# Latent attention in head pairs, with the value matrix stationary in column halves of TensorE

## What was changed

The latent attention is written anew for pairs of heads, 48 pairs in a layer. For each block of 128 keys the values of one head, 128x64, become stationary, and the transposed probabilities, 128x128, move. The even head's product goes to partitions 0 to 63 of the output, the odd head's to 64 to 127, and the two alternate, block by block. The result is transposed (value width by queries), so VectorE copies it to SBUF (`lift`), TensorE turns it back with one transpose (`back`), and VectorE normalises it by pairs. The column of ones is no longer used: each exponential piece also writes its sum (`accum_out`), and VectorE adds the three sums of a head. The probabilities have a buffer for each head of a pair and for two pairs. The transposes and value products of the pair before stand between the score chunks of the present pair, in the order shown. The copies of the transposed blocks are divided anew, five of each pair's ten on ScalarE. The loop over queries is unrolled, and the `hold` increments are gone from this stage. The loads of queries and the stores of the output, left out below, are unchanged but for that.

```diff
 def phase_latent_attention(core, l, keys):
-    nc, d, hold = core.nc, core.dram, core.hold
+    nc, d = core.nc, core.dram
     n_keys = PAST + LAT
-    tiles = [(i * P, P) for i in range(n_keys // P)]
-    groups = -(-len(tiles) // 4)
+    n_tiles = n_keys // P
     chunks = [(c, min(c + CHUNK, n_keys)) for c in range(0, n_keys, CHUNK)]
     pieces = [(0, 1024), (1024, 2048), (2048, n_keys)]
     halves = [(0, 1536), (1536, n_keys)]
+    groups = [range(g, min(g + 4, n_tiles)) for g in range(0, n_tiles, 4)]
+    n_groups = len(groups)
+    HP = N_MLA // 2
+    pairs = [(t, hp) for t in range(NQ) for hp in range(HP)]
+    n_pairs = len(pairs)
     with ExitStack() as mem:
-        qT = mem.enter_context(nc.sbuf_tensor("t_qT", [MLA_D, 2, N_MLA, P], F32))
-        part = mem.enter_context(nc.sbuf_tensor("t_part", [P, 2, 2], F32))
-        at = Attention(core, mem, "t", 5, n_keys, len(pieces))
-        ident_in, part_done = core.sem("t_ident_in"), core.sem("t_part_done")
+        def sb(name, shape):
+            return mem.enter_context(nc.sbuf_tensor(name, shape, F32))
+        ident = sb("t_ident", [P, P])
+        qT = sb("t_qT", [MLA_D, 2, N_MLA, P])
+        part = sb("t_part", [P, 2, 2])
+        top = sb("t_top", [P, 2])
+        psum_of = sb("t_sums", [P, 2, 2, 3])
+        total = sb("t_total", [P, 2])
+        rsum = sb("t_rsum", [P, 2, 2])
+        probs = sb("t_probs", [P, 2, 2, n_keys])
+        probsT = sb("t_probsT", [P, 2, n_tiles, P])
+        oT = sb("t_oT", [P, P])
+        out = sb("t_out", [P, 2, N_MLA, HD])
+        ps_s = mem.enter_context(nc.psum_tensor("t_ps_s", [P, 5 * CHUNK], F32))
+        ps_t = [mem.enter_context(nc.psum_tensor(f"t_ps_t{e}", [P, 4, P], F32)) for e in range(2)]
+        ps_o = mem.enter_context(nc.psum_tensor("t_ps_o", [P, 2, 2 * P], F32))
+        ident_in = core.sem("t_ident_in")
+        q_in = [core.sem(f"t_q{p}_in") for p in range(2)]
+        out_sent = [core.sem(f"t_out{p}_sent") for p in range(2)]
+        score_done, max_done, exp_done = (core.sem(f"t_{n}") for n in ("score_done", "max_done", "exp_done"))
+        turn_done = [core.sem(f"t_turn{e}_done") for e in range(2)]
+        turn_moved = [core.sem(f"t_turn{e}_moved") for e in range(2)]
+        value_done, o_moved, back_done, out_done = (core.sem(f"t_{n}") for n in ("value_done", "o_moved", "back_done", "out_done"))
         with nc.Block() as block:
...
             @block.scalar
             def _(act):
-                def exp(u):
-                    act.wait_ge(at.max_done, u.n + 1)
-                    hold(act, "act")
-                    for lo, hi in pieces:
-                        nc.scalar.activation(at.probs[:, u.p, lo:hi], at.ps_s[:, lo:hi], ACT.Exp,
-                                             bias=at.stat[:, u.p:u.p + 1]).then_inc(at.exp_done, 1)
-
-                def move(u):
-                    at.to_sbuf(act, "act", lambda o, i: nc.scalar.activation(o, i, ACT.Copy), u, 0, groups, tiles)
-
-                def body(pair, before):
-                    for u, last in units_of(pair, before):
-                        if last:
-                            move(last)
-                        exp(u)
-                move(Unit(over_queries(act, body), UNITS - 1))
+                def exp(i, e):
+                    u = 2 * i + e
+                    act.wait_ge(max_done, u + 1)
+                    for c, (lo, hi) in enumerate(pieces):
+                        nc.scalar.activation(probs[:, i % 2, e, lo:hi], ps_s[:, lo:hi], ACT.Exp, bias=top[:, e:e + 1],
+                                             accum_out=psum_of[:, i % 2, e, c:c + 1]).then_inc(exp_done, 1)
+                def move(j, g, e):
+                    n = len(groups[g])
+                    act.wait_ge(turn_done[e], j * n_groups + g + 1)
+                    nc.scalar.activation(probsT[:, e, 4 * g:4 * g + n, :], ps_t[e][:, 0:n, :], ACT.Copy).then_inc(turn_moved[e], 1)
+                for i in range(n_pairs + 1):
+                    j = i - 1
+                    if j >= 0:
+                        move(j, 0, 0)
+                        move(j, 0, 1)
+                        move(j, 1, 0)
+                    if i < n_pairs:
+                        exp(i, 0)
+                    if j >= 0:
+                        move(j, 3, 0)
+                        move(j, 3, 1)
+                    if i < n_pairs:
+                        exp(i, 1)
             @block.vector
             def _(dve):
-                def maximum(u):
-                    for i, (lo, hi) in enumerate(halves):
-                        dve.wait_ge(at.score_done, u.n * 2 + (i + 1))
-                        hold(dve, "dve")
-                        nc.vector.tensor_reduce(part[:, u.p, i:i + 1], at.ps_s[:, lo:hi], AX, ALU.max)
+                def maximum(i, e):
+                    u = 2 * i + e
+                    for c, (lo, hi) in enumerate(halves):
+                        dve.wait_ge(score_done, u * 2 + c + 1)
+                        nc.vector.tensor_reduce(part[:, e, c:c + 1], ps_s[:, lo:hi], AX, ALU.max)
+                    if u > 1:
+                        dve.wait_ge(exp_done, 3 * (u - 1))
                     dve.drain()
-                    nc.vector.tensor_reduce(at.stat[:, u.p:u.p + 1], part[:, u.p, :], AX, ALU.max, negate=True)\
-                        .then_inc(at.max_done, 1)
-
-                def move(u):
-                    for g in range(1, groups):
-                        at.to_sbuf(dve, "dve", nc.vector.tensor_copy, u, g, groups, tiles)
-
-                def body(pair, before):
-                    for u, last in units_of(pair, before):
-                        maximum(u)
-                        if last:
-                            move(last)
-                            if u.h == 0:
-                                at.normalise(dve, last.q)
-                last = over_queries(dve, body)
-                move(Unit(last, UNITS - 1))
-                at.normalise(dve, last)
+                    nc.vector.tensor_reduce(top[:, e:e + 1], part[:, e, :], AX, ALU.max, negate=True).then_inc(max_done, 1)
+                def move(j, g, e):
+                    n = len(groups[g])
+                    dve.wait_ge(turn_done[e], j * n_groups + g + 1)
+                    nc.vector.tensor_copy(probsT[:, e, 4 * g:4 * g + n, :], ps_t[e][:, 0:n, :]).then_inc(turn_moved[e], 1)
+                def lift(j):
+                    dve.wait_ge(value_done, j + 1)
+                    nc.vector.tensor_copy(oT[:, :], ps_o[:, 0, 0:P]).then_inc(o_moved, 1)
+                def invert(j):
+                    dve.wait_ge(exp_done, 6 * (j + 1))
+                    nc.vector.tensor_reduce(total[:, :], psum_of[:, j % 2, :, :], AX, ALU.add)
+                    dve.drain()
+                    nc.vector.reciprocal(rsum[:, j % 2, :], total[:, :])
+                def normalise(j):
+                    t, hp = pairs[j]
+                    dve.wait_ge(back_done, j + 1)
+                    if t > 1 and hp == 0:
+                        dve.wait_ge(out_sent[t % 2], 16 * (t // 2))
+                    nc.vector.tensor_tensor(out[:, t % 2, 2 * hp:2 * hp + 2, :], ps_o[:, 0, P:2 * P].rearrange("p (h e) -> p h e", e=HD),
+                                            rsum[:, j % 2, :].unsqueeze(2).broadcast_to([P, 2, HD]), ALU.mult).then_inc(out_done, 1)
+                for i in range(n_pairs + 2):
+                    j, o = i - 1, i - 2
+                    if o >= 0:
+                        lift(o)
+                        normalise(o)
+                    if i < n_pairs:
+                        maximum(i, 0)
+                    if 0 <= j < n_pairs:
+                        move(j, 1, 1)
+                        move(j, 2, 0)
+                        move(j, 2, 1)
+                        invert(j)
+                    if i < n_pairs:
+                        maximum(i, 1)
+                    if 0 <= j < n_pairs:
+                        move(j, 4, 0)
+                        move(j, 4, 1)
             @block.tensor
             def _(pe):
-                def score(u):
-                    q = u.q
-                    if u.h == 0:
-                        pe.wait_ge(at.q_in[q.p], same_parity(q, 16) + 16)
-                        hold(pe, "pe")
-                    for c, (lo, hi) in enumerate(chunks):
-                        if not u.first and c in (0, 2, 4):
-
-                            pe.wait_ge(at.exp_done, u.n * 3 - 2 + c // 2)
-                            hold(pe, "pe")
-                        mm = nc.tensor.matmul(at.ps_s[:, lo:hi], qT[:, q.p, u.h, :], keys.kT[:, u.h, lo:hi], start=True, stop=True)
-                        if c in (2, 4):
-                            mm.then_inc(at.score_done, 1)
-
-                def values(u):
-                    at.turn_and_multiply(pe, u, u.first, tiles, groups, lambda k: keys.v[:, k, u.h, :])
-
-                def body(pair, before):
-                    for u, last in units_of(pair, before):
```

(110 more changed lines are left out.)

## What the kernel has to compute

```python
def blocked_attention(q, k, v, scale):      # q: 2048 queries, k and v: 256 + 2048 keys
    ...
    def one(qi):                            # 128 queries
        s = jnp.einsum('bqhd,bkhd->bhqk', qi, k).astype(jnp.float32) * scale
        p = jax.nn.softmax(s, -1).astype(v.dtype)
        return jnp.einsum('bhqk,bkhd->bqhd', p, v)
...
    km, vm = mla_kv(ckv_n, krope, l, P, True)         # 6 heads, key width 96, value width 64
    kc, vc = mla_kv(ckv_ctx, krope_ctx, l, P, False)
    o_m = blocked_attention(qm, jnp.concatenate([kc, km], 1), jnp.concatenate([vc, vm], 1), MLA_SCALE)
```

## Baseline

| what | value |
|---|---|
| median of 3 runs | 7756.72 us (7752.94 to 7758.02) |
| profiled execution | 7757.32 us, its span 7755.9 us |
| TensorE busy (matmul) | 6498.4 us, 84% of the span |
| TensorE weight loads | 4406.9 us |
| VectorE busy | 3202.0 us, 41% |
| ScalarE busy | 1867.6 us, 24% |
| mean granted TensorE clock | 0.931 |

### Profiler output for the unedited kernel

The page is one execution under the profiler, slowest core; times in us unless marked ns, Lnnn a source line. Parts: engine busy times, 40 slices in busy tenths (PEclk is TensorE's granted clock), DMA queues, the critical chain, the costliest instruction groups (busy, mean ns, idle before and its releaser), DMA issues. The chain is left out here.

```text
span 7755.9 us, 141180 instructions
## 1 busy us (share of the span) xinstructions
PE 6498.4 (84%) x56924; PEld 4406.9 (57%) x56924; DVE 3202.0 (41%) x5454; ACT 1867.6 (24%) x3312; POOL 656.8 (8%) x644
## 2 busy tenths in 40 slices
PE   6999969955876799998989999699288659999989
PEld 1444448853663577676434444588266536767754
DVE  0233344453445354444313333444344444545433
ACT  0111123322332222222111111233033322222221
POOL 0000024330000000000000000343200000000000
PEclk9999979987997899999999999899699879999999
DMA  7111122222001000001431111222400010000023
GB/s 258 46 53 54 44 77 72 73 72 65 13 21 38 22 9 9 9 9 47 143 126 46 50 54 48 85 71 65 113 11 13 25 43 10 9 9 9 9 92 122
DMA packets 357981, 414.89 MB, mean 53 GB/s; under 512 B 130678, under 2 KB 286838, under 8 KB 356398
## 3 DMA queue, kind: packets, MB, share of 16 engines
q1 hardware_dynamic: 331056, 330.43, 13.5%
q0 software_dynamic: 17552, 67.25, 2.7%
q10 hardware_dynamic: 8816, 8.96, 0.4%
HBM read 263.23 MB, written 143.33 MB: 52 GB/s over the span
## 5 line engine op out<-in xcount | busy, mean ns | idle before, releaser
L585 PE MATMUL a_ps_p<-a_w,a_hT 128*128 128x512 f32 (+1 forms) x3808 | 1605.0, 582 | 0.6 <-DVE a_hT L439 0.6
L585 PEld LDWEIGHTS a_ps_p<-a_w,a_hT 128*128 128x128 f32 x3808 | 720.4, 190 | 847.4 <-issue 820.2
L1389 PE MATMUL t_ps_o<-l_v_all,t_probsT 128*128 128x65 f32 x6912 | 889.0, 274 | 89.9 <-ACT t_probsT L1960 88.1
L1389 PEld LDWEIGHTS t_ps_o<-l_v_all,t_probsT 128*128 128x128 f32 x6912 | 830.8, 191 | 158.0 <-issue 133.7
L2007 PE MATMUL t_ps_s<-l_kT_all,t_qT 96*128 96x512 f32 (+1 forms) x1920 | 815.3, 573 | 51.2 <-issue 29.9
L1975 DVE TENSOR_REDUCE t_part<-t_ps_s 128x1 f32<-128x1536 f32 (+1 forms) x384 | 504.1, 1353 | 721.8 <-PE t_ps_s L2007 721.8
L2007 PEld LDWEIGHTS t_ps_s<-l_kT_all,t_qT 96*128 96x128 f32 x1920 | 361.5, 196 | 440.3 <-issue 440.1
L1412 DVE COPY t_probsT<-t_ps_t 128x512 f32<-128x512 f32 (+1 forms) x768 | 480.0, 625 | 312.9 <-PE t_ps_t L1377 302.4
L1956 ACT ACTIVATE t_probs<-t_ps_s,t_stat 128x1024 f32<-128x1024 f32 (+1 forms) x576 | 476.6, 898 | 167.4 <-DVE t_stat L1977 167.4
L1377 PE MATMUL t_ps_t<-t_ident,t_probs 128*128 128x128 f32 x3456 | 506.8, 273 | 0.0
L2264 PE MATMUL e_ps_y<-e_w,e_mT 128*128 128x512 f32 x1088 | 477.3, 597 | 13.8 <-DMA e_w<-w_out 13.8
(11 more groups left out here) (276 smaller groups left out, 8275.8 us busy)
## 6 DMA issues: line engine op xcount, KB each, us to landing
s_feat<-conv_rwkv SPq DMA_DIRECT2D x68, 704.0 KB, 5.0
m_w<-w_mod SPq DMA_DIRECT2D x12, 2048.0 KB, 7.8
a_w<-w_in SPq DMA_DIRECT2D x12, 2048.0 KB, 18.7
conv_rwkv<-a_cv SPq DMA_DIRECT2D x34, 640.0 KB, 2.9
feat_attn<-a_fT SPq DMA_DIRECT2D x34, 576.0 KB, 3.5
a_x<-stream SPq DMA_DIRECT2D x34, 512.0 KB, 3.7
e_x<-stream POOLq DMA_DIRECT2D x34, 512.0 KB, 5.9
e_mix<-mix_tok SPq DMA_DIRECT2D x34, 512.0 KB, 5.5
```

The source lines that it names most:

```text
L585: mm = nc.tensor.matmul(ps_p[c % 4][:, 0:hi - lo], hT[:, k, :], w[:, k, lo:hi], start=(k == 0), stop=(k == KD - 1))
L1389: mm = self.nc.tensor.matmul(self.ps_o[:, h, :], self.probsT[0:width, k, :], v_of(k), start=(k == 0), stop=(k == len(tiles) - 1))
```

## Measured

Change in run time: -5.7%.

The changed kernel takes 7310.94 us (median of 4 runs, 7304.24 to 7316.5) against 7756.68 us. The ratio is 0.9426, with a 95% interval of 0.9409 to 0.9442: it is faster by 446 us. All of it lies in the latent attention. From the first score to the last output the stage took 1053.7 us in each layer before and takes 830.9 us after; twice the difference, 222.8 us, is 446 us.

What follows compares the result with a forecast made beforehand. TensorE was taken to bound the latent attention at 24.1 us for each of 96 pairs; 18.7 us of work plus 0.5 us of waits would save 470 us. The forecast was 7300 us, range 7210 to 7540 us.

Steps and rivals of the forecast that it cites:

- the halves overlap: Value products of the two heads, alternating between column halves, were expected to overlap, at 65 ns a record.
- the old product is paced by its weight load: Old value product: 129 ns a record for 65 moving columns, set by the 128-column weight load.
- without overlap: Case where column halves do not overlap: value records some 113 ns, a pair 22.5 us, time near 7600 us.
- the value product's share: Latent attention's value products: 72 records a pair take 4.7 us instead of 9.3.
- 24.1 us a pair: Latent attention before: TensorE's three groups with small idle times, about 2,310 us over 96 pairs.
- 19.2 us a pair after the change: Latent attention after: 18.7 us of TensorE work and some 0.5 us of waits.
- the waits: TensorE's waits in the latent attention: some 0.5 us a pair after the change, moderate risk of new ones.
- predicted saving of 470 us: Whole latent attention: 4.9 us saved for each of 96 pairs, giving about 7290 us.
- The rival: Latent attention: halves do not overlap, TensorE waits another 3 us a pair, about 7890 us; chance of slower 0.04.
- The two stretches of other work between the score blocks: TensorE's transposes and value records, about 4.2 and 3.1 us a pair, just enough to cover the exponentials' 2.9 us.

## Review

### Why the prediction was right, and where its sum was not

**The main cause.** The kernel became faster by 446 us (ratio 0.9426) mainly because the value products of two heads now run at the same time in the two column halves of TensorE. Their records start in twos, 9 ns apart and then 100 ns, so a record costs 54.5 ns inside a group; the group of all of them went from 889.0 to 462.3 us busy. With both heads' products in one half, for 64 of the 72 records of a pair of heads, and the sum over groups of key blocks left out, 354 of the 446 us were gone (7659.47 us, ratio 0.9882).

**Right: the halves overlap.** The prediction took 65 ns a record from products of the RWKV scans; measured are 462.3 / 6912 = 67 ns. Its evidence was weaker than it said. The scans' products are 64 rows by 64 columns, a quarter of the array and not a half, and by the kernel's code each next one changes both the half of the partitions that it reads and the half that it writes. That two column halves overlap when both use all 128 rows was not in those rows; the gaps of 9 and 100 ns show it. The Trainium skill says in "TensorEngine Tiling (Array Packing)", section "Key Properties", that different tiles of the array can load weights and multiply in parallel, and in "Stationary-Streaming Swap + Column Tiling" under "Performance Considerations" that with a moving operand of at most 64 columns the two operands are to be swapped and the columns tiled. The trace agrees with both: the starts are 9 ns apart, and the swap gained only together with the second half.

**Right: the old product is paced by its weight load, and the swap alone would not help.** The prediction said that the 128-column weight load paced the old product, that 128 moving columns alone would need 113 ns, and that without overlap the time would be near 7600 us. The old form does keep 112 ns a record with only 64 columns moving, and 128 moving columns in one half take 109 ns. The swap removes one limit and brings another of the same size. Without overlap the swap cost more than the prediction said: 7659.47 us (ratio 0.9882), 104 us more than with the probabilities stationary in the same order of work (7583.65 us, ratio 0.9748). The pace inside a group does not differ enough for that. Some 24 us of it are longer gaps at the edges of the groups, and most of the rest is, by estimate from the timelines, the return transpose and slower changes to the value product. In the changed kernel the weight load is no limit: with half of the columns moving, records came every 29.5 ns and the time was 7211.49 us (ratio 0.9273).

**Mis-sized: the value product's share, 4.6 us a pair.** This term was (129 - 65) ns for 72 records, 440 us in all. Putting the old form back alone cost 250 us, 2.6 us a pair. The 129 ns were busy time divided by count; they hold the latency at the end of each small group, in which the next group already runs. Inside a group the old records are 112 ns apart, and 16 of them hand over after 1.73 us, 108 ns each, against 1.03 us after. The changed form also pays at each change to and from it: transposes hand over to the value product after 0.59 us in place of 0.45. For the same reason the prediction's 24.1 us a pair was too long; the stage took 1053.7 us for 48 pairs, 21.95 us each. The three groups' 2211 us and the 126 us of idle time in the two layers are more than the two stages of 1053.7 us, since busy times of groups on one engine overlap. Its 19.2 us a pair after the change were too long as well: 830.9 us for 48 pairs are 17.3 us. The stage's own start and end should have been read.

**Mis-sized: the waits.** The prediction let them fall from 1.0 us a pair (24.1 less 8.5, 5.3 and 9.3) to 0.5, which is 48 us in all; it gave no reason for the half, and its 100 us for before are less than the 141 us that stand beside the groups. Idle time fell from 63.6 to 6.5 us in the first layer, 113 us in all. The old order, scores first and then all transposes and products of the unit before, made TensorE wait up to 0.7 us for ScalarE's first copy in each of 192 units, 88.1 us; in the changed kernel this wait is 0.0. With the scores of a head put back in one piece the kernel took 7381.37 us (ratio 0.9490), 50 us more, and a wait for ScalarE's copy was back in each pair. And at eight loop turns TensorE stood still for 3.3 to 4.5 us, behind which scores ran at the lower clock for a while (clock 0.72 in one such stretch); the prediction had no term for these. The kernel before with this loop unrolled took 7710.23 us, ratio 0.9940: 47 us. The Trainium skill states in "TensorE: Matmul & The Clock Gate", section "Why this matters for your kernels", that gaps between bursts of matmuls lower the clock. The trace agrees: behind a gap of 3.58 us the weight loads of the scores came every 0.85 us in place of 0.43 for some 3 us.

**The sum.** Of 446 us the product's form has 250 (354 of overlap less 104 for the swap itself). The other 196 are order, unrolling and the small rest. Unrolling has 47 of them, if it is worth in the changed kernel what it was in the kernel before. Some 149 are left for the new order of the work and the small rest (no hold increments, 64 instead of 65 columns, VectorE's division by pairs). The order's share is only bounded: 50 us hang on the interleaving with the score chunks, and 88 us of waits for copies are gone. The other parts of the rest were not tried one by one. That the predicted saving of 470 us came close to 446 is in good part luck. Its product term, 4.6 us less 0.15 for the return transpose, was some 180 us too large, and of the 196 us of order and unrolling it had only its half microsecond of waits a pair, some 150 us too little.

**The rival.** That halves would not overlap and the finer order would make TensorE wait came true in neither part. The two stretches of other work between the score blocks were long enough: scores waited for exponentials four times, for 10.1 us in all. And without overlap alone, both heads in one half, the kernel was still not slower than before (ratio 0.9882).

### What to carry to other kernels

If the moving operand is narrow (here 64 columns against a 128-column weight load at 112 ns), swap the operands only when two results can be put in different column halves, and alternate them; the swap alone lost 104 us here, and together with the overlap it gained 250 us. With four blocks of one head before four of the other, some overlap remained and the gain was smaller by 192 us. Do not add the busy times of groups on one engine to get the length of a stage: read its first and last record, and take the cost of an operation from the start of one group to the start of the next. Look for waits of half a microsecond that recur in each unit, and for gaps at the turns of a loop with a slow stretch behind them, before a change is credited with all that it brings.

### What the runs showed of the hardware that was not expected

- TensorE does not keep the halves apart as strictly as the program orders them: with eight records for one half followed by eight for the other, the sixth record to start was the first of the second half, some 6 ns after the fifth, in all 288 groups of that size; gaps of 52 to 57 ns follow. Why it begins so early was not tried.
- The pace of records in alternate halves is 54.5 ns with 128 moving columns and 29.5 ns with 64. In one half it is 109 ns with 128 columns. At 64 columns a pair of records takes 59 ns, about what one record with 64 stationary columns and 2 moving takes in the scans (58 ns), so whether the moving columns or the weight loads set that pace is open.
- A change between 128-column transposes and products of 64 columns costs time at both edges: the first gap inside the group is 153 to 160 ns and the gap to the next transpose 203 ns, where the form with 128 stationary columns has 58 and 112.
- A sum taken with an exponential costs a record of its own on ScalarE, 199 ns for each of 576 pieces. There is no sign that it cost time here, as ScalarE was busy for half of the stage and TensorE waited 0.4 us for its copies in all; no run leaves the sums out.
- One turn of the loop over queries costs TensorE 3.3 to 4.5 us without work, about 6 us with the slow clock behind it (47 us for eight turns). The profile shows nothing that it waited for, and with the loop unrolled the stalls are gone.
